# Conditioning with c's 18 columns stationary and the split weight moving, and prompt scores over 64 rows per head

## The chip, the core and the metric

One core of a Trainium2 chip runs the whole program in one launch. Its engines work side by side and meet only at semaphores: TensorE (PE in the profile, with its weight loads as PEld), VectorE (DVE), ScalarE (ACT), GpSimd (POOL) and SyncE (SP, which here only issues DMAs). The metric is the device time of one execution in microseconds (us); lower is better.

## The reference

The program is one layer of a streaming encoder over 512 prompt tokens (one sequence) and 8 sequences of 16 new tokens with 512 cached ones. What the change touches is the conditioning (six groups of 1024 values per sequence, nine sequences in all) and the stick-breaking scores of the prompt:

```python
ada = jax.nn.silu(c) @ w_ada + b_ada                 # c (B, 1024), w_ada (1024, 6144)
sh1, sc1, gt1, sh2, sc2, gt2 = jnp.split(ada[:, None, :], 6, axis=-1)
h = rmsnorm(x, g_mix_pre) * (1 + sc1) + sh1
sb_q, sb_k, sb_v, q_lat, ckv, krope = jnp.split(h @ w_in, IN_SPLITS, axis=-1)
...
def stick_breaking_block(q, k, v, q_pos, k_pos):     # 8 heads of 64
    z = jnp.einsum('bqhd,bkhd->bhqk', q, k).astype(jnp.float32) * (SB_HEAD_DIM ** -0.5)
    valid = k_pos[None, :] < q_pos[:, None]
    log_keep = jnp.where(valid, jax.nn.log_sigmoid(-z), 0.0)
    tail = lax.cumsum(log_keep, axis=3, reverse=True) - log_keep
    a = jnp.where(valid, jnp.exp(jax.nn.log_sigmoid(z) + tail), 0.0)
    return jnp.einsum('bhqk,bkhd->bqhd', a.astype(v.dtype), v)
...
x = x + gt1 * rmsnorm(merged @ w_out, g_mix_post)
h2 = rmsnorm(x, g_ffn_pre) * (1 + sc2) + sh2
x = x + gt2 * rmsnorm(peer(h2, ...), g_ffn_post)
```

## The kernel before

The program is written engine by engine: each phase is a function in which every engine has its own list of instructions, run in the order written, and the waits on semaphores are placed by hand. A barrier of all engines stands between two phases, so nothing of one phase runs beside another. Eight phases follow each other; the change touches the first three.

**First phase** (`phase_condition_and_project`). `w_ada` is 1024 by 6144. Its first 2048 columns (shift and scale of the mixing layer) are multiplied here, the other 4096 in the third phase. SP loads eight pieces of 1 MB, 256 columns by all 1024 rows each, into four buffers `wada`, then loads the five tiles of x behind the first four pieces and the first part of `w_in` (`win_raw`, 2 MB) behind the last. PE takes every 128x128 block of `w_ada` as the stationary operand, in float32, and moves c against it: nine columns `cT`, repeated to 99 so that the moving operand is wider (L385). So the result stands with model columns on partitions, as the modulation wants it. ACT meanwhile squares the five tiles of x (L297), loads the table for the square root, takes it, normalises two tiles (L306) and then rounds `win_raw` to the high half of a split weight (L338); DVE subtracts for the low half (L478). A product of split operands is three float32r matmuls: high by high, high by low, low by high. DVE then adds the bias (L486), turns the first tile into `hT` (L541, L543), ACT rounds it (L312), DVE subtracts (L504), and PE starts the projection (L417). From there on PE does 120 matmuls per group of 512 columns and is followed by ACT and DVE.

**Second phase** (`phase_latents`). Low-rank queries, keys and values. At its start POOL clears two buffers `qz` (L618) and copies the 64 rows of each head's queries into the half of its buffer (L624), the other half staying zero; ACT squares and DVE forms means (L740, L741) before PE's first work.

**Third phase** (`phase_prompt_attention`). Sixteen rounds: four query tiles of 128, and in each four pairs of heads; the keys of a round are 128, 256, 384 or 512 wide (`W(r)`). PE's order in a round is: transposes of the softmax weights `pr`, the latent-attention scores of the next round (L903, L905), the values over `pT`, the stick-breaking scores of the next round (L892, L894), sixteen stationary blocks of `w_ada` with 99 moving columns (L939), transposes of the stick-breaking weights (`t`, L915), and values over `aT` (L927). ACT turns the scores into a softplus in three passes (L846, L848, L850), DVE adds the positive part (L984), copies half of the transposed weights (`aT`, L972), scans twice (L1002), subtracts (L1004); ACT takes the exponential (L875). ACT copies the other half of `aT` (L866). The loads of `wada_b` have two buffers, each refilled when its round's matmuls are done. POOL has nothing to do.

The scores of a head multiply 128 rows, of which 64 are the zeros of `qz`. The accumulator of the sixteen rounds is one PSUM bank; at the end of the phase DVE adds the bias in one instruction (L1014) and forms the scale of the second half of the layer.

The rest (sample attention, output projection, expert keys, gates, experts) is some 1870 us and the same in both kernels.

## Time and profile before

| | us |
|---|---|
| time, three runs: median (lowest to highest) | 2322.91 (2314.93 to 2334.07) |
| profiled execution: span, first to last instruction | 2312.5 |
| first phase | 186.6 |
| second phase | 78.1 |
| third phase | 178.1 |
| the other five phases | 1869.7 |

The profile lists the profiled execution by its span alone; the fastest of the timed runs is 2.4 us above it. In the rows a name such as `PS<-aT,vt` is output and inputs, PS being the accumulator memory (PSUM); `x16` is a count of instructions; the bracket at a row's end is how long the engine was idle before it, and who ended that. A float32 matmul leaves two records, a float32r matmul one. PEclk is the granted TensorE clock as a share of 2.4 GHz.

### The profile page before, as it was taken

The numbers are of one execution on the slowest core, as the hardware profiler recorded it, in microseconds if no ns is written. First come the engines' busy times: TensorE is split into PE (matmuls) and PEld (weight loads), VectorE is DVE, ScalarE is ACT, GpSimd is POOL, SyncE is SP. The second block draws the span as 40 slices with busy tenths as digits, with TensorE's granted clock in tenths as the row PEclk, the third lists the DMA queues.
The fourth block names the chain that finished last, engine by engine and source line by source line (L and its number), as shares of the span: only waits on it lengthen the run. The fifth ranks groups of instructions, "written<-read, shape, count | busy, mean of one in ns | idle before, by whom it ended". The sixth has DMA issues, their size and how long they took to land.

```text
span 2312.5 us, 35072 instructions
## 1 busy us (share of the span) xinstructions
PE 2098.5 (91%) x12499; PEld 1832.8 (79%) x12499; DVE 1607.3 (70%) x3194; ACT 818.7 (35%) x1534; POOL 916.3 (40%) x684
## 2 busy tenths in 40 slices
PE   6997899788899996477799999999999999999997
PEld 6895587666765995366698899998899989989996
DVE  2423356343324899998688888888888888888887
ACT  2313245332233111499233333333334333333333
POOL 0001000000000234200676767776676767767773
PEclk9998999999999998699899999999999999999999
DMA  8211132324260000253999999999999999999995
GB/s 274 89 42 54 61 122 92 119 88 135 66 266 1 1 2 1 86 214 152 361 357 365 361 358 369 354 377 347 367 360 368 364 355 371 354 371 359 366 363 188
DMA packets 193926, 537.68 MB, mean 233 GB/s; under 512 B 19845, under 2 KB 76458, under 8 KB 191658
## 3 DMA queue, kind: packets, MB, share of 16 engines
q1 hardware_dynamic: 119808, 267.53, 32.4%
q0 software_dynamic: 73728, 268.47, 30.4%
q8 instruction: 45, 0.74, 0.1%
q10 hardware_dynamic: 298, 0.55, 0.1%
q14 instruction: 47, 0.39, 0.0%
HBM read 505.35 MB, written 31.15 MB: 232 GB/s over the span
## 4 chain that ended last, share of the span: by engine, by line
PE 45%; DVE 6%; DMA 5%; issue 2%; DVEq 1%; SPq 0%; POOL 0%; ACT 0%; POOLq 0%
PE PS L2200 20%; PE PS L2212 20%; PE PS L2189 4%; DMA u<-in_u_experts 4%; DVE second L1954 2%; DVE first L1953 1%; DVE first L1949 1%; PE PS L1970 1%; DMA gates<-stage 0%; DVE rows L2249 0%; DVE v_l L2290 0%; DVE vacc L2263 0%; POOL rows L1864 0%; DVEq L1954 0%; ACT uT_h L2124 0%
## 5 line engine op out<-in xcount | busy, mean ns | idle before, releaser
L1864 POOL DMA_INDIRECT rows<-in_v_experts,eidx x256 | 426.2, 1665 | 76.8 <-issue 70.5
L1864 POOL DMA_INDIRECT rows<-in_u_experts,eidx x256 | 274.1, 1071 | 207.3 <-POOLq L160 140.8
L2200 PE MATMUL PS<-h_hi,uT_h 128*128 128x384 f32 x1024 | 354.8, 346 | 0.0
L2200 PE MATMUL PS<-h_hi,uT_l 128*128 128x384 f32 x1024 | 344.5, 336 | 0.0
L2200 PE MATMUL PS<-h_lo,uT_h 128*128 128x384 f32 x1024 | 343.3, 335 | 0.0
L2263 DVE SCALAR_TENSOR_TENSOR vacc<-rows,egate,vacc 128x1024 f32<-128x1024 f32 x254 | 329.7, 1298 | 2.2
L2239 DVE TENSOR_TENSOR uT_l<-PS,uT_h 128x512 fp32r<-128x512 f32 x256 | 177.2, 692 | 199.4 <-ACT uT_h L2124 199.3
L2249 DVE SCALAR_TENSOR_TENSOR rows<-rows,htok 128x1024 f32<-128x1024 f32 x256 | 312.3, 1225 | 0.0
L2212 PE MATMUL PS<-v_h,a_h 128*128 128x512 f32 x768 | 311.5, 406 | 0.0
L2212 PE MATMUL PS<-v_l,a_h 128*128 128x512 f32 x768 | 300.7, 391 | 0.0
L2124 ACT ACTIVATE uT_h<-PS 128x512 fp32r<-128x512 f32 x256 | 153.4, 599 | 362.1 <-PE PS L2189 361.9
L2212 PE MATMUL PS<-v_h,a_l 128*128 128x512 f32 x768 | 238.5, 391 | 0.0
L2117 POOL TENSOR_TENSOR gl<-gl,gt 128x384 f32<-128x384 f32 x128 | 134.9, 1054 | 216.5 <-ACT gl L2168 216.4
L2200 PEld LDWEIGHTS PS<-h_lo,uT_h 128*128 128x128 f32 x1024 | 193.5, 189 | 0.0
L2200 PEld LDWEIGHTS PS<-h_hi,uT_h 128*128 128x128 f32 x1024 | 193.5, 189 | 0.0
L2200 PEld LDWEIGHTS PS<-h_hi,uT_l 128*128 128x128 f32 x1024 | 192.9, 188 | 0.0
L1637 POOL TENSOR_TENSOR hot<-hot,topf 128x4096 bf16<-128x4096 bf16 x4 | 28.4, 7099 | 406.3 <-DVE hot L1812 406.3
L2168 ACT ACTIVATE gl<-PS 128x384 f32<-128x384 f32 x128 | 62.9, 492 | 332.6 <-PE PS L2200 332.6
L2189 PE MATMUL PS<-const,u 128*128 128x128 f32 x1024 | 156.1, 275 | 19.6 <-DVE uT_l L2239 7.8
L2212 PEld LDWEIGHTS PS<-v_h,a_l 128*128 128x128 f32 x768 | 144.5, 188 | 31.5
L2212 PEld LDWEIGHTS PS<-v_l,a_h 128*128 128x128 f32 x768 | 145.1, 189 | 26.2
L2212 PEld LDWEIGHTS PS<-v_h,a_h 128*128 128x128 f32 x768 | 144.8, 189 | 26.4
(351 smaller groups left out, 3652.0 us busy)
## 6 DMA issues: line engine op xcount, KB each, us to landing
u<-in_u_experts SPq DMA_DIRECT2D x128, 512.0 KB, 7.6
vraw<-in_v_experts SPq DMA_DIRECT2D x128, 512.0 KB, 6.2
gt<-gates SPq DMA_DIRECT2D x32, 768.0 KB, 9.3
gates<-stage SPq DMA_DIRECT2D x5, 4096.0 KB, 11.5
wada_b<-in_w_ada SPq DMA_DIRECT2D x16, 1024.0 KB, 5.2
wada<-in_w_ada SPq DMA_DIRECT2D x8, 1024.0 KB, 10.1
kc<-in_cache_sb_k SPq DMA_DIRECT2D x8, 1024.0 KB, 8.1
vc<-in_cache_sb_v SPq DMA_DIRECT2D x8, 1024.0 KB, 5.5
```

The costliest lines, as they stand in the source:

```text
L1637: sync(pool.tensor_tensor(hot[:], hot[:], topf[t % 2][:].unsqueeze(3).broadcast_to((P, NQ, TOPK, TOPK)), ALU.mult))
L1864: pool.indirect_dma_start(out=rows[slot][:], out_offset=None, in_=A["u_experts" if kind == "u" else "v_experts"][0], in_offset=bass.Indire ...
L1954: dve.tensor_tensor(second[g][:], C["iota"].unsqueeze(1).broadcast_to((P, G, NKEYS)), sel[:, 1, bass.ds(token, G)].unsqueeze(2).broadcast_ ...
L2117: pool.tensor_tensor(act_by_block, act_by_block, gt[e][:, :, c, :], ALU.mult).then_inc(S["weighed"], 1)
L2124: act.activation(uT[q % 2][HI][:, 4 * b:4 * b + 4, :], PS[:, 0, :].rearrange("p (k n) -> p k n", k=4), ACT.Copy).then_inc(S["uT_hi"], 1)
L2168: act.activation(gl[q % 2][:], PS[:, 1, 0:DN], ACT.Gelu).then_inc(S["gelu"], 1)
L2189: mm = pe.transpose(PS[:, 0, j * P:(j + 1) * P], u[q % UR][:, k * P:(k + 1) * P], ident)
L2200: mm = pe.matmul(PS[:, 1, 0:DN], uT[q % 2][w][:, k, :], h[m][:, k, :], start=k == 0 and (w, m) == PASSES[0], stop=k == KD - 1 and (w, m) = ...
L2212: mm = pe.matmul(PS[:, 2 + 2 * t + b, :], a[q % 2][w][:, t * P:(t + 1) * P], v[q % 2][m][:, b * 512:(b + 1) * 512], start=fresh and (w, m) ...
L2239: dve.tensor_tensor(uT[q % 2][LO][:, 4 * b:4 * b + 4, :], PS[:, 0, :].rearrange("p (k n) -> p k n", k=4), uT[q % 2][HI][:, 4 * b:4 * b + 4 ...
L2249: dve.scalar_tensor_tensor(out=row[:], in0=row[:], scalar=1.0, in1=htok[:, t, :], op0=ALU.mult, op1=ALU.mult, accum_out=dots[:, t, j:j + 1 ...
L2263: dve.scalar_tensor_tensor(out=vacc[:, t, :], in0=row[:], scalar=egate[:, t, j:j + 1], in1=vacc[:, t, :], op0=ALU.mult, op1=ALU.add).then_ ...
```

## The change

Conditioning no longer takes `w_ada` as the stationary operand. c is split into a high and a low half (`cs`, 9 + 9 columns, float32r) and these 18 columns are stationary; the weight moves, itself split. So every piece of `w_ada` must first be split on the chip. In the first phase ACT rounds it (`upper_conditioning`) and DVE subtracts; there are eight half units of 512 rows by 512 columns, two split buffers of each half, and 64 matmuls of 512 moving columns instead of 128 of 99. In the third phase ACT rounds a piece in each round and POOL subtracts it in four instructions; there are 16 matmuls of 256 columns per round. The result stands with 18 rows on partitions, so it is copied to SBUF by ACT (`ada_row`, `ada_rows`), turned by 16 and 32 small transposes, and its two halves are added by DVE. In the first phase ACT's eight roundings now stand ahead of the squares of x, and DVE's low halves of `win_raw` behind the bias.

The stick-breaking scores take `qT` and `kT` on the 64 rows of the head, so `qz` goes, with POOL's clearing and copying in the second phase; both scores of a pair stand ahead of the two masks. The pieces of the third phase get three buffers, the first loaded in the second phase; results of both values share one PSUM bank, and DVE copies `osT` ahead of `pT`.

```diff
# first phase, ACT
+            def upper_conditioning(i):
+                act.wait_ge(wada_in[i % SLOTS_A], 16 * (i // SLOTS_A + 1))
+                if i >= 2:
+                    act.wait_ge(ada_psum, i - 1)
+                act.activation(wada_split[i % 2][HI][:], wada[i % SLOTS_A][:], ACT.Copy).then_inc(ada_hi, 1)
+
+            def conditioning_rows(n):
+                act.wait_ge(ada_psum, 2 * n + 2)
+                if n >= 2:
+                    act.wait_ge(ada_turned, n - 1)
+                act.activation(ada_row[n % 2][:], PS[0:2 * NC_, 2 + n % 2, :], ACT.Copy).then_inc(ada_rows, 1)
+
+            for i in range(NWA):
+                upper_conditioning(i)
+                if i % 2 == 0 and i:
+                    conditioning_rows(i // 2 - 1)
             for t in range(NT):
                 act.wait_ge(x_in[t], 16)
...
                 act.activation(junk[:], x[:, t, :], ACT.Square, accum_out=stat[:, 0, t:t + 1]).then_inc(x_sq, 1)
+                if t == 0:
+                    conditioning_rows(NU - 1)
...
# first phase, PE
             for i in range(NWA):
-                pe.wait_ge(wada_in[i % SLOTS_A], 16 * (i // SLOTS_A + 1))
-                for j in range(WA):
-                    m = i * WA + j
-                    for k in range(KD):
-                        mm = pe.matmul(PS[:, 2, m * NC_:(m + COPIES) * NC_], wada[i % SLOTS_A][:, k, j * P:(j + 1) * P],
-                                       cT[:, k, :].unsqueeze(1).broadcast_to((P, COPIES, NC_)), start=k == 0, stop=k == KD - 1)
+                n = i // 2
+                if i % 2 == 0 and n >= 2:
+                    pe.wait_ge(ada_rows, n - 1)
+                pe.wait_ge(ada_lo, i + 1)
+                for k in range(KH):
+                    for w in (HI, LO):
+                        mm = pe.matmul(PS[0:2 * NC_, 2 + n % 2, :], cs[:, i % 2 * KH + k, :], wada_split[i % 2][w][:, k, :],
+                                       start=i % 2 == 0 and k == 0 and w == HI, stop=i % 2 == 1 and k == KH - 1 and w == LO)
                 mm.then_inc(ada_psum, 1)
+                if i % 2 == 0 and n:
+                    turn_rows(n - 1)
+            turn_rows(NU - 1)
...
# first phase, DVE
+            for i in range(NWA):
+                dve.wait_ge(ada_hi, i + 1)
+                dve.tensor_tensor(wada_split[i % 2][LO][:], wada[i % SLOTS_A][:], wada_split[i % 2][HI][:], ALU.subtract).then_inc(ada_lo, 1)
...
-            lower_columns(0, 0)
-            lower_columns(0, 1)
-            dve.wait_ge(ada_psum, NWA)
+            dve.wait_ge(ada_turned, NU)
...
             dve.wait_ge(ada_ready, 3)
+            lower_columns(0, 0)
+            lower_columns(0, 1)
...
# second phase, POOL
-            for j in range(2):
-                pool.memset(qz[j][:], 0.0).then_inc(qz_ready, 1)
-            pool.wait_ge(qz_ready, 2)
-            for j in range(2):
-                own = slice(j * HD, (j + 1) * HD)
-                if j:
-                    pool.wait_ge(qz_ready, 3)
-                pool.tensor_copy(qz[j][own], qT[own, :, 0:SEQ]).then_inc(qz_ready, 1)
...
# third phase, POOL
-            pass
+            for r in range(R):
+                pool.wait_ge(S["ada_hi"], r + 1)
+                for n in range(PIECES):
+                    ks = slice(n * KD // PIECES, (n + 1) * KD // PIECES)
+                    pool.tensor_tensor(wada_lo[r % NW][:, ks, :], wada[r % NW][:, ks, :], wada_hi[r % 2][:, ks, :], ALU.subtract
+                                       ).then_inc(S["ada_lo"], 1)
...
# third phase, ACT, at the end of a round
                 transposed(r, aT, "aT_psum", "aT0", "os_psum")
+                act.wait_ge(S["ada_psum"], r + 1)
+                act.activation(ada_rows[:, 2 * r * P:2 * (r + 1) * P], PS[0:2 * NC_, 7, 0:2 * P], ACT.Copy).then_inc(S["ada_row"], 1)
                 if r + 1 < R:
                     transposed(r + 1, pT, "mT_psum", "mT0", "om_psum")
+                if r + 2 < R:
+                    upper_conditioning(r + 2)
...
# third phase, PE
-                    pe.matmul(PS[:, j, 0:W(r)], qz[j][:, hp, i * P:(i + 1) * P], kT[:, hp, 0:W(r)], start=True, stop=False)
+                    own = slice(j * HD, (j + 1) * HD)
+                    pe.matmul(PS[:, j, 0:W(r)], qT[own, hp, i * P:(i + 1) * P], kT[own, hp, 0:W(r)], start=True, stop=False)
+                for j in range(2):
                     mm = pe.matmul(PS[:, j, i * P:(i + 1) * P], ident, C["drop"], start=False, stop=True)
...
             def conditioning(r):
-                pe.wait_ge(wada_in[r % 2], 16 * (r // 2 + 1))
+                pe.wait_ge(S["ada_lo"], PIECES * (r + 1))
                 if r:
-                    pe.wait_ge(S["os_out"], r)
-                for j in range(2):
-                    m = 2 * r + j
-                    for k in range(KD):
-                        mm = pe.matmul(PS[:, 6, P + m * NC_:P + (m + COPIES) * NC_], wada[r % 2][:, k, j * P:(j + 1) * P],
-                                       cT[:, k, :].unsqueeze(1).broadcast_to((P, COPIES, NC_)), start=k == 0, stop=k == KD - 1)
+                    pe.wait_ge(S["ada_row"], r)
+                for k in range(KD):
+                    for w in (wada_hi[r % 2], wada_lo[r % NW]):
+                        mm = pe.matmul(PS[0:2 * NC_, 7, 0:2 * P], cs[:, k, :], w[:, k, :],
+                                       start=k == 0 and w is wada_hi[r % 2], stop=k == KD - 1 and w is wada_lo[r % NW])
...
# third phase, PE, last round
+                if r == R - 1:
+                    turn_conditioning(range(NREST - 2), R - 1)
                 transposes(r, t2, "a_ready", r + 1, (("mT0", r + 1), ("mT1", r + 1)), "aT_psum")
-                values(r, vt, aT, ("aT0", "aT1"), "os_out", 6, "os_psum")
+                values(r, vt, aT, ("aT0", "aT1", "om_out"), 0, "os_psum")
+            turn_conditioning(range(NREST - 2, NREST), R)
```

At the start of the program, ACT's row before (from the exponential of c to the rounding of `win_raw`):

```order
L292 ACTIVATE cexp<-PS 128x72
L297 ACTIVATE junk,stat<-x 128x1024 x5
L299 ACT_TABLE_LOAD
L299 ACTIVATE stat<-stat 128x5
L306 ACTIVATE xn_68<-x,stat 128x1024
L306 ACTIVATE xn_69<-x,stat 128x1024
L338 ACTIVATE win_h_60<-win_raw 128x2048 x2
```

and the same engine after, from the sixth of the eight roundings on (`wada_h` is the high half of a piece, `ada_row` the copied result):

```order
L305 ACTIVATE wada_h_70<-wada_65 128x2048
L305 ACTIVATE wada_h_68<-wada_66 128x2048
L311 ACTIVATE ada_row_72<-PS 18x512
L305 ACTIVATE wada_h_70<-wada_67 128x2048
L321 ACTIVATE junk,stat<-x 128x1024
L311 ACTIVATE ada_row_73<-PS 18x512
L321 ACTIVATE junk,stat<-x 128x1024 x4
L325 ACT_TABLE_LOAD
L325 ACTIVATE stat<-stat 128x5
L332 ACTIVATE xn_75<-x,stat 128x1024
L332 ACTIVATE xn_76<-x,stat 128x1024
L364 ACTIVATE win_h_60<-win_raw 128x2048 x2
```

The squares, the root and the two normalised tiles now stand behind the last rounding, and the last copied result between the first square and the other four.

In the third phase, a round of ACT before (`t` is the stick-breaking score in work, `pr` the softmax weight, `aT` and `pT` their transposes):

```order
L875 ACTIVATE t_1838<-t_1838 128x2x128
L858 ACTIVATE pr,stat<-PS,stat 128x128 x2
L846 ACTIVATE t_1837<-PS 128x2x128
L848 ACTIVATE t_1837<-t_1837 128x2x128
L850 ACTIVATE t_1837<-t_1837 128x2x128
L880 ACTIVATE omT<-PS 128x128
L866 ACTIVATE aT<-PS 128x128
L866 ACTIVATE pT<-PS 128x128
```

and after:

```order
L940 ACTIVATE t_1853<-t_1853 128x2x128
L914 ACTIVATE pr,stat<-PS,stat 128x128 x2
L902 ACTIVATE t_1852<-PS 128x2x128
L904 ACTIVATE t_1852<-t_1852 128x2x128
L906 ACTIVATE t_1852<-t_1852 128x2x128
L945 ACTIVATE omT<-PS 128x128
L922 ACTIVATE aT<-PS 128x128
L948 ACTIVATE ada_rows<-PS 18x256
L922 ACTIVATE pT<-PS 128x128
L930 ACTIVATE wada_bh_1857<-wada_b_1351 128x2048
```

Two instructions are added: the copy of the result between the two copied transposes, and the rounding of a piece at the round's end.

POOL's row of the second and third phase before (the third phase has none):

```order
L616 MEMSET krpad 128x5x64
L618 MEMSET qz_1330 128x2048
L618 MEMSET qz_1331 128x2048
L624 COPY qz_1330<-qT 64x2048
L624 COPY qz_1331<-qT 64x2048
```

and after, with the first three rounds of the third phase (the branches and ISA rows are the change of phase):

```order
L673 MEMSET krpad 128x5x64
L655 UNCONDITIONAL_BRANCH
L158 ISA
L886 UNCONDITIONAL_BRANCH
L892 ISA
L892 TENSOR_TENSOR wada_bl_1859<-wada_b_1349,wada_bh_1857 128x512 x4
L892 TENSOR_TENSOR wada_bl_1860<-wada_b_1350,wada_bh_1858 128x512 x4
L892 TENSOR_TENSOR wada_bl_1861<-wada_b_1351,wada_bh_1857 128x512 x4
```

POOL's work moves from the start of the second phase into all sixteen rounds of the third, as 64 instructions of two SBUF inputs each.

## Rows read from the trace of the kernel before

**Rows 1.** Phases: length, busy us of PE, PEld, DVE, ACT, POOL, clock, DMA.

```profile
0.00:186.60 186.60, 160.91 (x990) 149.18 (x990) 50.70 (x58) 42.92 (x45) 0.21 (x5) 0.97 0.37 125
186.60:264.68 78.08, 59.56 (x226) 33.02 (x226) 25.15 (x64) 26.60 (x56) 7.63 (x5) 0.89 0.12 40
264.68:442.80 178.12, 161.00 (x1248) 136.89 (x1248) 97.08 (x195) 82.30 (x177) 0.00 (x0) 0.98 0.29 95
```

**Rows 2.** Timeline of the first phase's start: start, length, what [idle before].

```profile
11.86 31.66 PE L385 MATMUL PS<-cT,wada 128*128 128x99 f32 x256 [1.51 <-DVE cT L468]
...
19.89 1.06 ACT L297 ACTIVATE junk<-x 128x1024 f32<-128x1024 f32 x1 [9.27 <-DMA x<-in_x_prompt]
...
27.95 2.19 ACT L306 ACTIVATE xn<-x,stat 128x1024 f32<-128x1024 f32 x2 [0.26 <-DVE stat L474]
...
43.19 3.71 ACT L338 ACTIVATE win_h<-win_raw 128x2048 fp32r<-128x2048 f32 x2 [13.05 <-DMA win_raw<-in_w_in]
...
45.14 4.49 DVE L478 TENSOR_TENSOR win_l<-win_raw,win_h 128x2048 fp32r<-128x2048 f32 x2 [17.22 <-ACT win_h L338]
...
50.38 0.69 DVE L541 TENSOR_TENSOR hT<-PS,coef 128x512 f32<-128x512 f32 x1
...
55.53 0.80 PE L417 MATMUL PS<-win_h,hin_hi 128*128 128x512 f32 x1 [10.27 <-DVE hin_lo L504]
```

**Rows 3.** DMA in the second half of the conditioning loads.

```profile
26.00:40.00 14.00, 14.00 (x126) 13.89 (x125) 0.36 (x2) 3.85 (x6) 0.00 (x0) 1.00 1.07 357
```

**Rows 4.** Timeline of the first phase's end: 24 float32r matmuls of 320 columns between two evacuations.

```profile
160.48 0.49 DVE L527 TENSOR_SCALAR qT<-PS 128x320 f32<-128x320 f32 x1 [3.01 <-PE PS L452]
164.00 0.49 DVE L527 TENSOR_SCALAR qT<-PS 128x320 f32<-128x320 f32 x1 [3.03 <-PE PS L452]
```

**Rows 5.** Timeline of the second phase's start.

```profile
190.51 3.84 POOL L624 COPY qz<-qT 64x2048 f32<-64x2048 f32 x2
...
192.57 1.81 DVE L740 TENSOR_SCALAR stat<-stat 128x5 f32<-128x5 f32 x1 [6.96 <-ACT junk L632]
194.29 0.16 DVE L741 TENSOR_SCALAR stat<-stat 128x5 f32<-128x5 f32 x1
```

**Rows 6.** PE in a round of 512 keys.

```profile
408.81 3.71 PE L939 MATMUL PS<-cT,wada_b 128*128 128x99 f32 x32
412.35 1.04 PE L915 MATMUL PS<-const,t 128*128 128x128 f32 x8
414.22 1.55 PE L927 MATMUL PS<-aT,vt 128*64 128x128 f32 x16 [0.83 <-ACT aT L866]
...
420.40 1.12 PE L892 MATMUL PS<-kT,qz 128*128 128x512 f32 x2
```

**Rows 7.** DVE in the same round.

```profile
412.24 1.23 DVE L984 SCALAR_TENSOR_TENSOR t<-PS,t 128x1024 f32<-128x1024 f32 x1 [3.08 <-ACT t L850]
413.43 0.69 DVE L972 COPY aT<-PS 128x512 f32<-128x512 f32 x1
```

**Rows 8.** Waits of the third phase: us in total, times, longest.

```profile
DVE aT L972 <- PE PS L915: 21.1, 12, 6.1
```

**Rows 9.** A round of 128 keys.

```profile
290.10 3.71 PE L939 MATMUL PS<-cT,wada_b 128*128 128x99 f32 x32
...
294.06 0.29 DVE L972 COPY aT<-PS 128x128 f32<-128x128 f32 x1 [2.03 <-PE PS L915]
```

**Rows 10.** Durations in the experts' phase (ns min/median/max), where POOL and DVE meet.

```profile
L2117 POOL TENSOR_TENSOR gl<-gl,gt x128: 1006/1021/1603, 1119.9 to 2290.5; 128x384 f32<-128x384 f32 x128
...
L2249 DVE SCALAR_TENSOR_TENSOR rows<-rows,htok x256: 1209/1216/2435, 1108.3 to 2219.9; 128x1024 f32<-128x1024 f32 x128
...
L2239 DVE TENSOR_TENSOR uT_l<-PS,uT_h x256: 678/692/696, 1102.6 to 2282.2; 128x512 fp32r<-128x512 f32 x128
```

**Rows 11.** The clock around the first round of the third phase.

```profile
266.70:269.02 2.32, 0.04 (x1) 0.00 (x0) 1.25 (x5) 1.51 (x7) 0.00 (x0) 1.00 1.04 364
...
273.70:276.80 3.10, 3.10 (x17) 3.10 (x16) 0.42 (x1) 1.38 (x4) 0.00 (x0) 0.50 0.00 0
```

More of the change, by code:

```diff
@@ L186, in phase_condition_and_project @@
     sb, sem, PS, ident = (env[k] for k in ("sb", "sem", "PS", "ident"))
[L187 removed]
+    const, vecT, adaT, coef, stat, cs, x, hT = (env[k] for k in ("const", "vecT", "adaT", "coef", "stat", "cs", "x", "hT"))
     GROUPS = [(SBW, SBW), (2 * SBW, SBW), (3 * SBW, LAT // 2), (3 * SBW + LAT // 2, LAT // 2), (0, SBW)]
@@ L543, in modulate, with conditioning_columns @@
     dve.tensor_tensor(dst, dst, h, ALU.add).then_inc(done, 1)
+def conditioning_columns(A, r):
+    c0 = (2 * KD + 2 * r) * P
+    return A["w_ada"][0].rearrange("(k p) m -> p k m", p=P)[:, :, c0:c0 + 2 * P]
 def phase_latents(nc, A, env):
@@ L562, in phase_latents @@
     wukT = sb("wukT", 123.5, [HD, H, CK, P])
-    qz = [sb(f"qz{j}", 46 + 8 * j, [P, SBW // P, SEQ]) for j in range(2)]
+    wada = [sb(f"wada_b{i}", at, [P, KD, 2 * P]) for i, at in enumerate((171, 66, 123.5))]
+    wada_in = [nc.alloc_semaphore(f"pa_wada_in{i}") for i in range(len(wada))]
     krpad = sb("krpad", 10, [P, NT, QK])
@@ L797, in phase_prompt_attention @@
     sb, sem, PS, C, ident = (env[k] for k in ("sb", "sem", "PS", "C", "ident"))
-    stat, qz, kT, vt, qmT, kmT, vm = (env[k] for k in ("stat", "qz", "kT", "vt", "qmT", "kmT", "vm"))
+    stat, qT, kT, vt, qmT, kmT, vm = (env[k] for k in ("stat", "qT", "kT", "vt", "qmT", "kmT", "vm"))
     osT = sb("osT", 135, [P, SBW // P, N])
@@ L827, in _ @@
         def _(sp):
-            for r in range(R):
-                if r >= 2:
-                    sp.wait_ge(S["ada_psum"], r - 1)
-                c0 = (2 * KD + 2 * r) * P
-                sp.dma_start(wada[r % 2][:], A["w_ada"][0].rearrange("(k p) m -> p k m", p=P)[:, :, c0:c0 + 2 * P]).then_inc(wada_in[r % 2], 16)
+            for r in range(1, R):
+                if r >= NW:
+                    sp.wait_ge(S["ada_psum"], r - NW + 1)
+                sp.dma_start(wada[r % NW][:], conditioning_columns(A, r)).then_inc(wada_in[r % NW], 16)
         @block.gpsimd
         def _(pool):
-            pass
+            for r in range(R):
[4 more added lines that the diff above has]
+                                       ).then_inc(S["ada_lo"], 1)
         @block.scalar
@@ L916, in transposes, with values @@
                 mm.then_inc(S[done], 1)
-            def values(r, v, wT, need, free, bank, done):
+            def values(r, v, wT, need, col, done):
                 i, hp = ROUNDS[r]
@@ L1011, in _ @@
             attended(R - 1)
-            dve.wait_ge(S["ada_psum"], R)
-            dve.tensor_tensor(adaT[:, 2 * KD:NM, :], rest.rearrange("p (m c) -> p m c", c=NC_),
-                              vecT[:, 2 * KD:NM].unsqueeze(2).broadcast_to((P, NREST, NC_)), ALU.add).then_inc(S["ada_ready"], 1)
+            dve.wait_ge(S["ada_turned"], 2)
+            halves = PS[:, 2:4, 0:2 * KD * 2 * NC_].rearrange("p b (m s c) -> p b m s c", s=2, c=NC_)
+            rest = adaT[:, 2 * KD:NM, :].rearrange("p (b m) c -> p b m c", b=2)
+            bias = vecT[:, 2 * KD:NM].rearrange("p (b m) -> p b m", b=2)
+            for b in range(2):
+                dve.tensor_tensor(rest[:, b], halves[:, b, :, 0, :], bias[:, b].unsqueeze(2).broadcast_to((P, 2 * KD, NC_)), ALU.add
+                                  ).then_inc(S["ada_step"], 1)
+            dve.wait_ge(S["ada_step"], 2)
+            for b in range(2):
+                dve.tensor_tensor(rest[:, b], rest[:, b], halves[:, b, :, 1, :], ALU.add).then_inc(S["ada_step"], 1)
+            dve.wait_ge(S["ada_step"], 4)
+            dve.sem_inc(S["ada_ready"], 1)
             dve.wait_ge(S["ada_ready"], 1)
```

84 lines of the change are left out of this document (59 added, 25 removed).

## The prediction

> **What bounds the kernel now.** I read the phases' windows first, then the timeline of each place the diff touches, then the waits of the third phase. PE is busy 161 of 187 us in the first phase, 161 of 178 in the third [rows 1]. The five later phases are not touched, so everything happens within 443 us of a span of 2312.5.
>
> In the first phase PE multiplies `w_ada` from 11.86 to 43.5 us without a gap, while the loads run at 357 GB/s [rows 2, 3]. The reader should see that ACT squares x at 19.89 and has normalised two tiles by 30.1, long before it needs `win_raw`, and then sits idle 13 us until that lands at 43.19; from there a chain through ACT, DVE, ACT, DVE leads to PE's start at 55.53, 12.3 us later [rows 2]. That arrival starts the chain; the conditioning itself ends just in time.
>
> In the third phase a round of 512 keys is balanced: PE's conditioning takes 3.54 us (408.81 to 412.35), then the transposes, and it waits 0.83 us for `aT` [rows 6]. DVE, meanwhile, has waited for ACT's softplus, adds from 412.24 to 413.47 and copies `aT` at 413.43 at once [rows 7]: both routes end together. In a round of 128 keys DVE sits idle 2.03 us until PE's transposes are there [rows 9]: there PE alone is late. Over the phase DVE waits 21.1 us for those transposes, of which one wait of 6.1 is the end of the phase, so 15 us over 11 waits [rows 8].
>
> **First phase, the change's cost.** PE's 128 float32 matmuls (31.66 us) become 64 float32r ones of 512 columns. 24 of 320 columns take 3.52 us [rows 4], 0.147 each, so 0.235 for 512 by proportion and 15.0 us in all. This was not what set the end, so it returns nothing by itself. What sets it now is the order of ACT. The same bytes are loaded: 1.05 MB at 357 GB/s is 2.9 us a piece, 5.9 us for `win_raw`, so the last piece lands near 37.3 if `win_raw` still lands at 43.2. Its rounding has the size of one of `win_raw`'s (3.71 for two, 1.86), its subtraction 2.25 (4.49 for two) [rows 2], its eight matmuls 1.9, or 3.75 at half the clock. The two split buffers tie these: two pieces per 1.86 + 2.25 + 1.9 to 3.75 and about 0.3 of hand-overs, 3.2 to 4.1 us a piece against 2.9 for the load; that puts the last rounding at 37.3 to 39. Then, on ACT in order: rounding to 39.2 to 40.9; one square; a wait for the last piece's product (subtraction and matmuls, to 43.4 to 47) and its copy, which I take as 0.6 (DVE's copy of 128x512 from PSUM is 0.69 [rows 7]), so 44 to 47.6; the other squares, the table, the root. From the first square to the normalised tiles were 8.06 us (19.89 to 27.95), less one square of 1.06, 7.0; two tiles 2.19 [rows 2]. So `win_raw` is rounded at 53.2 to 56.8 and not at 43.19, 10.0 to 13.6 us later. DVE's bias steps between its last low half (49.63) and the first tile (50.38) are done before, which gives back 0.75. PE starts 9.3 to 12.9 us later, and I take **+11**. Nothing hides it: projections follow PE to the phase's end. If ACT's late steps were no later than `win_raw`, this term would be -1.
>
> **Second phase.** `stat` of 128x5 takes DVE 1.81 us where the next instruction of the same kind takes 0.16, and it ends when POOL's second copy does (190.51 + 3.84 = 194.35) [rows 5]. The copies are gone, so 1.65 us comes back: **-1.65**. The first load of the third phase's pieces is queued on SP ahead of outputs that nobody here waits for: nothing.
>
> **Third phase, gain.** 16 matmuls of 256 columns are 16 x 0.117 (3.52/24, by 256/320) = 1.88 us instead of 3.54: 1.66 a round, 26.6 in sixteen. But a round gains no more than DVE waited: full in the four rounds of 128 keys, nothing in those of 512; the bound is the 15 us of rows 8. The scores on 64 rows: a matmul of 512 keys is a pair of records of 1.12 us, of which 0.17 lies under the next, as with conditioning (3.71 recorded, 3.54 to the next) [rows 6]: 0.95. If the second head runs beside the first, a round saves that at 512 keys and a quarter of it at 128, 9.5 us in sixteen rounds; if behind it, nothing. Values over `aT`, whose two heads write different halves of the accumulator's partitions, take 16 records in 1.55 us, 0.097 each, where conditioning takes 0.116 [rows 6], so different parts of the array overlap somewhat. I take less than half, 4.
>
> The Trainium skill, TensorEngine Tiling (Key Properties and Theoretical Speedup), says that tiles of the array run in parallel, up to twice as fast for a contraction of 64, and that a switch of the tiling drains the engine. The trace agrees in part, for columns (0.097 against 0.116 us). By it the scores alone would give 9.5, and the sum would be 5 us lower.
>
> ACT takes some back: a rounding of 1.86 and a copy of about 0.4 (0.6 above, of half the columns) per round, in front of the exponential and the next softmax. Of 15 + 4 I keep **-8** (bounds 0 and -24.5). The turning at the end, 30 small transposes ahead of the last round's and two behind it, with three more DVE steps, I bound by nothing and by 0.13 us a transpose (1.04 for eight [rows 6]): **+2** (0 to 4).
>
> **Third phase, loss.** POOL gets 64 subtractions of 128x512. 128x384 took 1.02 [rows 10], so 1.36 each, 87 us in 178: busy half of the time. What that does to DVE the rows show three ways. A tensor_scalar from SBUF waited out a whole copy of POOL [rows 5]. An instruction with two SBUF inputs takes 1.22 and at worst 2.44, just when POOL's own worst is 1.60 against 1.02; one with a PSUM input never stretched (0.68 to 0.70 in 256) [rows 10]. In a round six DVE instructions are of the first two kinds: the scale of the peak, two scalings of `pr`, two scans with `ones`, and the reciprocal, 96 in all. Met half of the time, for half a piece (0.68): 96 x 0.5 x 0.68 = 33 us of DVE's waiting. Scans and peak lie on the loop, the scalings hardly; in rounds of 512 keys POOL is done before the scans. I take half, **+16**, between 0 and 33.
>
> The Trainium skill, SBUF — State Buffer (SBUF: two separate sides), calls the pair of ports that DVE and GpSimd share an exclusive lock for a whole instruction. The 1.81 us agree; by it all six kinds wait as long as a piece lasts, which is the upper end, 17 us more than the sum.
>
> **Clock.** With conditioning halved PE idles about 2.5 us in a round of 512 keys instead of 0.83. Once in this phase it idled so: 2.3 us of idleness from 266.7 on, and by 273.7 the granted clock is 0.50, the 1.2 GHz level [rows 11]. That stretch of 3.1 us at half the clock does 1.6 us less of PE's work. The eight rounds of 384 and 512 keys will have gaps near that. I take three falls, **+5** (0 to 13).
>
> **Sum.** +11 - 1.65 - 8 + 2 + 16 + 5 = +24.4. The span is 2312.5 and the fastest run 2314.93, the median 2322.91; I add to the median: **2347**.
>
> **Rivals.**
> 1. DVE and POOL do not meet: POOL's pieces fall where DVE waits for others. For it: rounds of 512 keys, where POOL is done in time. Against it: the 1.81 us of rows 5. The third phase is then -8 + 2, no loss of clock: 2322.9 + 9.4 - 6 = 2326. Chance 0.2.
> 2. They meet at every turn and the clock falls in most rounds: 25 for the contention and 12 for the clock instead of 16 and 5: 2347 + 16 = 2363. For it: the wait of rows 5 lasted as long as the copy; against it: six of some fourteen DVE instructions of a round are of the kind that waits. Chance 0.2. The Trainium skill's lock, above, would make this the case.
> 3. Faster: PE alone bounds every round. Place: the wait for `aT`; price: all 26.6 + 9.5 us saved, no contention, with +2 of the end. 2322.9 + 9.4 - 34.1 = 2298. It decides as soon as more than 9.4 us of the cut reach the rounds' period, against what rows 6 and 7 show of balanced routes. Chance 0.04.
> 4. The change does not do what it says: matmuls with 18 stationary columns cost as much as those of 128. Nothing in the trace has so few columns. Conditioning stays at 3.5 a round, PE stays full: the gain falls to 4, the clock holds: 2346. Chance 0.06; its time is the forecast's.
>
> **How the numbers follow.** The forecast has 0.5. Its own range is 2337 to 2357 (first phase +9.3 to +12.9, contention 8 to 24). One per cent, about what a measurement here can tell from no change, is 23 us: 2346 is the line, and the forecast lies on it. Slower by over 1%: half of the forecast (0.25), rival 2 (0.18), a little of rival 4 (0.03): 0.46. Faster by over 1% only with rival 3: 0.03. Within: 0.51. The range reaches to rival 1 and takes in most of rival 2: 2322 to 2364.
>
> **What would show it.** Right: in the first phase the first square of x starts after 37 us, `win_raw` is rounded after 50, PE projects from 64 to 68. The instruction of 1.81 us takes 0.16. In the third phase conditioning takes under 2 us a round; scans or `stat` stretch by up to 1.4 us, beside POOL; rounds of 128 keys are no shorter, those of 512 near 13.5; a clock of 0.5 within rounds. Wrong: squares that start early; scans of unchanged length; a third phase under 172 us; or a conditioning that waits for POOL's low half.

## The result, and the profile after

The changed kernel takes 2326.86 us (median of 20 runs, 2319.22 to 2337.83), the one before 2320.41 (20 runs, 2313.77 to 2334.07): a ratio of 1.0032, 95% interval 1.0019 to 1.0045, or 6.5 us more. I had forecast 24.4 more.

The profiled execution after has a span of 2332.6 us. Its first three phases, in the view and columns of [rows 1]:

```profile
0.00:195.53 195.53, 152.52 (x814) 127.58 (x814) 69.55 (x69) 59.65 (x57) 0.20 (x4) 0.95 0.34 120
195.53:271.46 75.93, 59.06 (x226) 33.13 (x226) 23.50 (x64) 26.55 (x56) 0.36 (x1) 0.91 0.17 55
271.46:456.90 185.44, 145.01 (x1024) 110.78 (x1024) 128.44 (x198) 111.29 (x209) 81.25 (x64) 0.89 0.26 86
```

Against [rows 1]: +8.9, -2.1 and +7.3 us, 14.1 together. The reader is to see that in the third phase PE is busy 145 us and not 161, and its granted clock 0.89 and not 0.98: there is less for PE to do, and it does it at a lower clock.

The start of the first phase after, as a timeline (start, length, idle before and who ended it):

```profile
36.72 1.89 ACT L305 ACTIVATE wada_h<-wada 128x2048 fp32r<-128x2048 f32 x1
38.52 1.04 ACT L321 ACTIVATE junk<-x 128x1024 f32<-128x1024 f32 x1
52.27 3.69 ACT L364 ACTIVATE win_h<-win_raw 128x2048 fp32r<-128x2048 f32 x2
63.82 0.79 PE L456 MATMUL PS<-win_h,hin_hi 128*128 128x512 f32 x1 [9.05 <-DVE hin_lo L554]
```

The last rounding, then the first square at 38.5 (19.89 before, [rows 2]), `win_raw` rounded at 52.3 and not at 43.2, PE projecting at 63.8 and not at 55.5.

The third phase by lines, POOL and four groups of DVE: busy us, mean ns, then idle time before them. First after:

```profile
L892 POOL TENSOR_TENSOR wada_bl<-wada_b,wada_bh 128x512 fp32r<-128x512 f32 x64 | 81.2, 1301 | 160.8 <-ACT wada_bh L930 160.8
L1060 DVE TENSOR_SCALAR pr<-pr,stat 128x128 f32<-128x128 f32 (+3 forms) x32 | 34.2, 1110 | 0.6
L1081 DVE TENSOR_TENSOR_SCAN t<-const,t 128x128 f32<-128x128 f32 (+3 forms) x32 | 28.0, 914 | 0.0
L1063 DVE SCALAR_TENSOR_TENSOR t<-PS,t 128x256 f32<-128x256 f32 (+3 forms) x16 | 13.1, 817 | 4.9 <-ACT t L906 4.8
L1044 DVE TENSOR_SCALAR stat<-stat 128x2 f32<-128x2 f32 x16 | 8.3, 521 | 0.6
```

Then the same four groups of DVE in the kernel before:

```profile
L1002 DVE TENSOR_TENSOR_SCAN t<-const,t 128x128 f32<-128x128 f32 (+3 forms) x32 | 24.5, 807 | 0.0
L984 DVE SCALAR_TENSOR_TENSOR t<-PS,t 128x256 f32<-128x256 f32 (+3 forms) x16 | 13.2, 825 | 28.7 <-ACT t L850 28.7
L981 DVE TENSOR_SCALAR pr<-pr,stat 128x128 f32<-128x128 f32 (+3 forms) x32 | 10.9, 384 | 0.6
L965 DVE TENSOR_SCALAR stat<-stat 128x2 f32<-128x2 f32 x16 | 2.7, 170 | 0.6
```

DVE's instructions are stretched by 32.4 us: the scalings of `pr` by 23.3, the scale of the peak by 5.6, the scans by 3.5 (in the first rounds only); the sum, which reads PSUM, by nothing. In the right-hand column the sum's wait for ACT's softplus shrinks from 28.7 to 4.8: most of the stretch went into time in which DVE had waited. The waits of the phase (us in total, times, longest) say where the rest went. After:

```profile
PE PS L998 <- DVE aT L1051: 28.4, 13, 3.0
```

Before, PE waited for the same operand mostly by ACT's half of it:

```profile
PE PS L927 <- ACT aT L866: 9.8, 15, 0.9
PE PS L927 <- DVE aT L972: 0.5, 1, 0.5
```

One such place, in a round of 256 keys (POOL, DVE and PE in order of time):

```profile
305.25 5.08 POOL L892 TENSOR_TENSOR wada_bl<-wada_b,wada_bh 128x512 fp32r<-128x512 f32 x4 [3.53 <-ACT wada_bh L930]
...
306.63 2.59 DVE L1060 TENSOR_SCALAR pr<-pr,stat 128x256 f32<-128x256 f32 x2
...
309.14 0.68 DVE L1063 SCALAR_TENSOR_TENSOR t<-PS,t 128x512 f32<-128x512 f32 x1
309.74 0.28 DVE L1051 COPY aT<-PS 128x128 f32<-128x128 f32 x1
...
310.11 0.52 PE L998 MATMUL PS<-aT,vt 128*64 128x128 f32 x4 [2.01 <-DVE aT L1051]
```

Two scalings that had taken 0.7 us together take 2.6, since each waits for a piece of POOL's; the sum and the copy of `aT` queue behind them, and PE idles 2 us. What follows on PE, by windows:

```profile
310.34:313.76 3.42, 3.42 (x15) 2.84 (x12) 2.34 (x5) 2.04 (x2) 0.00 (x0) 0.50 0.61 214
313.76:320.58 6.82, 4.87 (x46) 3.72 (x45) 5.32 (x8) 4.20 (x12) 5.04 (x4) 1.00 0.21 65
```

For 3.4 us PE works at 1.2 GHz (the 0.50 in the row). Eight rounds have such a fall. From one conditioning to the next, each of these eight is 1.05 to 1.4 us longer than its counterpart before; of the seven others six are 0.4 to 1.6 us shorter and the last is 0.2 longer.

### The profile page after: what moved, and what is told of

Same layout as the page of the kernel before. It is cut to its first block, busy times and chain, and to the rows that moved or that the text cites. A ratio compares the mean times of both kernels' runs of the same rounds, so it can differ in the third digit from the quotient of the medians.

```text
span 2332.6 us, 34430 instructions
## 1 busy us (share of the span) xinstructions
PE 2073.1 (89%) x12099; PEld 1784.7 (77%) x12099; DVE 1654.4 (71%) x3208; ACT 863.3 (37%) x1578; POOL 988.9 (42%) x744
## 4 chain that ended last, share of the span: by engine, by line
PE 45%; DVE 6%; DMA 5%; issue 2%; DVEq 1%; SPq 0%; POOL 0%; ACT 0%; POOLq 0%
PE PS L2288 20%; PE PS L2300 20%; PE PS L2277 4%; DMA u<-in_u_experts 4%; DVE second L2042 2%; DVE first L2041 1%; DVE first L2037 1%; PE PS L2058 0%; DMA gates<-stage 0%; DVE vacc L2351 0%; DVE v_l L2378 0%; DVE rows L2337 0%; POOL rows L1952 0%; DVEq L2042 0%; ACT uT_h L2212 0%
## 5 line engine op out<-in xcount | busy, mean ns | idle before, releaser
L2277 PE MATMUL PS<-const,u 128*128 128x128 f32 x1024 | 156.3, 275 | 24.3 <-DMA u<-in_u_experts 11.7
L2277 PEld LDWEIGHTS PS<-const,u 128*128 128x128 f32 x1024 | 126.9, 141 | 50.1 <-issue 16.8
## 6 DMA issues: line engine op xcount, KB each, us to landing
wada<-in_w_ada SPq DMA_DIRECT2D x8, 1024.0 KB, 10.3
```

What stands on the lines that cost most here:

```text
L2277: mm = pe.transpose(PS[:, 0, j * P:(j + 1) * P], u[q % UR][:, k * P:(k + 1) * P], ident)
```

## The experiments

Thirteen runs; 6 and 7 repeat the two kernels, 11 repeats 10. The phases are those of each one's profiled execution, in us; a dash where the edit doesn't reach them. "Ratio" is to runs of the kernel before that were timed beside it. The profiles have noise of their own: the first phase took 193.9 to 197.8 us in the eight profiles that have the changed kernel's instructions there, and 186.6 to 187.5 in the four that have those of before.

| kernel | first | second | third | median | ratio (95%) |
|---|---|---|---|---|---|
| before | 186.6 | 78.1 | 178.1 | 2320.41 | |
| after | 195.5 | 75.9 | 185.4 | 2326.86 | 1.0032 (1.0019 to 1.0045) |
| 1 filling, 16 matmuls | - | - | 192.9 | 2338.18 | 1.0094 (1.0058 to 1.013) |
| 2 POOL nearly idle | - | - | 171.9 | 2315.51 | 0.9983 (0.9964 to 1.0002) |
| 3 `aT` ahead of the sum | - | - | 170.9 | 2320.3 | 1.0003 (0.9982 to 1.0025) |
| 4 POOL later | - | - | 182.3 | 2330.27 | 1.004 (1.002 to 1.006) |
| 5 filling, 8 matmuls | - | - | 176.0 | 2320.19 | 0.9996 (0.9978 to 1.0015) |
| 6 after, again | 195.8 | 76.0 | 185.3 | 2325.4 | 1.0013 (0.9995 to 1.003) |
| 7 before, again | 187.1 | 80.8 | 179.7 | 2320.36 | 0.9996 (0.9976 to 1.0016) |
| 8 POOL nearly idle, filling of 8 | - | - | 172.1 | 2313.9 | 0.9974 (0.9956 to 0.9992) |
| 9 both orders changed | 187.6 | - | 173.6 | 2312.46 | 0.9972 (0.9954 to 0.9991) |
| 10 scores alone | - | 76.2 | 172.8 | 2307.89 | 0.9946 (0.9925 to 0.9966) |
| 11 scores alone, again | - | 76.3 | 172.8 | 2309.0 | 0.9961 (0.9947 to 0.9975) |
| 12 low half on DVE | 189.7 | 76.2 | 185.6 | 2322.47 | 1.0015 (0.9997 to 1.0033) |
| 13 low half on DVE, earlier | 190.3 | 76.2 | 161.8 | 2297.97 | 0.9912 (0.9897 to 0.9926) |

**1. Filling PE's idle time.**

```diff
                 transposes(r, t2, "a_ready", ...)
+                for _ in range(16):
+                    pe.matmul(PS[HD:P, 7, 0:P], ident[:, HD:P], ident, start=True, stop=True)
                 values(r, vt, aT, ...)
```

> The changed kernel, with 16 matmuls of 64x128 on PE that nobody reads, behind the transposes of t in each round, where PE waits 2.0 to 3.0 us for DVE's copy of aT in 13 of 16 rounds. Theory (the clock): the eight falls of the granted clock to 0.50 inside the rounds come from these idle stretches, and each makes its round about 2 us longer; with the stretches filled no fall is left behind the second round, the rounds with falls become as short as the others, and the third phase goes from 185.4 to 167 to 171 us. Rival (the wait): the rounds are set by DVE's late copy of aT, whatever the clock; then PE's idle time is filled but the third phase stays at 182 to 188 us.

A miss of my own: the phase grew to 192.9. In its timeline the filling alone outlasts the wait:

```profile
446.20 3.38 PE L1033 MATMUL PS<-const 128*64 128x128 f32 x29
...
449.32 0.32 PE L998 MATMUL PS<-aT,vt 128*64 128x128 f32 x1
449.42 0.27 PE L1033 MATMUL PS<-const 128*64 128x128 f32 x1
```

A float32 matmul leaves two records, so 16 are 32 records and 3.5 us. No fall is left behind the second round, as the theory has it, but the time tells nothing between the theories; experiment 5 repeats it at half the size.

**2. POOL nearly idle.**

```diff
-                    pool.tensor_tensor(wada_lo[r % NW][:, ks, :], ...
+                    cols = slice(0, 2 * P if r < NW else 4)
+                    pool.tensor_tensor(wada_lo[r % NW][:, ks, cols], ...
```

> The changed kernel with POOL's subtractions cut from 512 to 8 columns each from the fourth round on, and the high half multiplied twice there (the low half's product is left out). Theory (POOL beside DVE): the scalings of pr go back from 34.2 to 11 to 13 us in the phase, the wait for aT from 28.4 to under 12, few falls of the clock are left, and the third phase takes 162 to 168 us. Rival (ACT: its rounding and its copy of the result stand in front of the exponential and make everything behind it late): PE still waits over 20 us for aT, and the phase stays over 176 us.

So from the fourth round on the kernel leaves out the low half's product. The phase fell to 171.9, but not for the whole reason that the theory gave. The scalings are short again; the wait for `aT` is not gone. From the phase by lines:

```profile
L1061 DVE TENSOR_SCALAR pr<-pr,stat 128x128 f32<-128x128 f32 (+3 forms) x32 | 14.2, 486 | 0.6
```

And from its waits:

```profile
DVE t L1064 <- ACT t L907: 22.8, 14, 2.4
PE PS L999 <- DVE aT L1052: 22.3, 13, 2.6
```

Without POOL's pieces DVE waits for the softplus again (22.8), and the copy of `aT`, written behind the sum, still makes PE wait 22.3. So PE's wait comes in the main from DVE's order, once conditioning is short; POOL's stretch fills a wait that was there. Three falls of the clock were left, in place of eight.

**3. `aT` ahead of the sum.** DVE's copy of `aT` moves in front of the instruction that waits for the softplus.

```diff
+                if r:
+                    transposed(r - 1, aT, "aT_psum", "aT1", "os_psum")
                 dve.wait_ge(S["soft2"], r + 1)
                 dve.scalar_tensor_tensor(out=t1[:, :, 0:w], ...
...
                 if r + 1 < R:
                     weights(r + 1)
-                transposed(r, aT, "aT_psum", "aT1", "os_psum")
+                else:
+                    transposed(r, aT, "aT_psum", "aT1", "os_psum")
```

> The changed kernel with DVE's copy of aT ahead of its sum of the positive part, not behind it. Theory (the order on DVE sets PE's wait): the transposes are there when DVE has scaled pr, so the copy comes 1.2 us earlier in a round of 512 keys and 0.6 in one of 256, PE's wait for aT falls from 28.4 to 10 to 18 us, at most four falls of the clock are left, and the third phase takes 168 to 177 us. Rival: the scans, behind the copy, start that much later and the loop runs over them; then the phase stays at 183 to 188 us.

As the theory had it: 170.9. POOL's work and its stretching are still there (the scalings take 34.3 us), and yet the phase is 14.5 us shorter:

```profile
PE PS L998 <- DVE aT L1051: 9.5, 7, 1.8
```

Not all of that wait is gone: PE's waits for DVE's `pT` grew from 4.2 to 11.7 us and those for ACT's half of `aT` from 1.7 to 8.7, so the three together fall from 34.3 to 29.9 only. But they are split into shorter ones (2.6 at most), and one fall of the clock is left in place of eight. At the price of a fall that experiments 5 and 8 give, most of the 14.5 us is the clock.

**4. POOL later.**

```diff
                 pool.wait_ge(S["ada_hi"], r + 1)
+                pool.wait_ge(S["p_ready"], 2 * (r + 1))
```

> The changed kernel with POOL waiting, before each piece, until DVE has scaled the pr of the same round. Theory (DVE and POOL exclude each other in instructions that read SBUF alone, whichever they are): pr's scalings go back from 34.2 to about 11 us, and the scans, which then lie beside POOL, grow from 28.0 to 45 to 60; the scans lie on the loop, so the third phase is no shorter, 183 to 198 us. Rival (the scans pass between POOL's pieces, or only the scalings suffer): the scans stay under 35 us and the phase falls to 168 to 175 us.

```profile
L1082 DVE TENSOR_TENSOR_SCAN t<-const,t 128x128 f32<-128x128 f32 (+3 forms) x32 | 43.4, 1393 | 0.0
...
L1061 DVE TENSOR_SCALAR pr<-pr,stat 128x128 f32<-128x128 f32 (+3 forms) x32 | 10.9, 384 | 0.6
```

The stretch moved from the scalings to the scans, just under the 45 to 60 expected, and the phase is 182.3, just under the 183. Scans are not spared; they only were not beside POOL. Beside it they are dearer than the scalings: from the fourth round on the rounds take 9.2 us more than in experiment 2, with the clock falling in the same two of them.

**5. Filling, half as much.** Eight matmuls in place of sixteen.

> The changed kernel with 8 matmuls of 64x128 that nobody reads behind the transposes of t: 16 of them took 3.5 us, longer than the wait that they were to fill; 8 should take 1.75. Theory (the clock): no fall of the granted clock is left behind the second round and the third phase takes 167 to 172 us instead of 185.4. Rival (the wait for aT sets the rounds at any clock): 182 to 188 us.

```profile
269.67:445.69 176.02, 161.18 (x1280) 128.57 (x1280) 130.41 (x198) 111.14 (x210) 81.76 (x65) 0.96 0.28 91
```

Neither: 176.0. No fall is left behind the second round, and the eight rounds that had one are shorter by 1.0 to 2.0 us, as the clock theory says, 12.9 together; but in others the filling overran the wait by up to 1.1. Only idle time was filled, and the phase is 9.4 us shorter: the clock is a cost of its own.

**6. After, again.**

> The changed kernel itself, profiled a second time: its profiled execution had a third phase of 185.4 us with eight falls of the clock inside the rounds and took 2334.4 us, where the median of its runs is 2326.9. Theory (whether a stretch of idleness of 2 us lets the clock fall differs from execution to execution): other rounds have the falls, fewer than eight, and the third phase takes 170 to 182 us, each fall 2 us. Rival (the program fixes them): the same eight rounds, 184 to 187 us. The first phase stays at 195 to 198 in both.

The rival held: the phase is 185.3, no round differs by more than 0.1 us from the first profile, and the same eight rounds have the falls. That it is the program alone which fixes them does not follow; see the last section.

**7. Before, again.**

> The kernel before, profiled a second time: its profiled execution lies at the fast end of its runs (2314.93, median 2320.4), that of the changed kernel at the slow end. Theory: the first three phases repeat within 1 us (186.6, 78.1, 178.2), as those of the changed kernel did, and what varies lies behind them, in the experts' phase; then the change costs 14 us in the first three phases in every execution and the medians hide part of it. Rival: the third phase of before varies too (other falls of the clock, 180 to 186 us), and the median of before contains it.

Neither as written: the first phase repeats to 0.5 us and the third to 1.6, with no fall inside its later rounds, but the second is 2.7 longer, so a part of the variation does lie in the first three phases. By which of the two executions of each kernel one takes, the first three phases of after exceed those of before by 9.4 to 14.3 us.

**8. POOL nearly idle and filling of 8.** The edits of 2 and 5 together.

> POOL's subtractions cut to 8 columns from the fourth round on (the low half's product is left out there, the high half multiplied twice) and the 8 matmuls that nobody reads behind the transposes of t: no contention in rounds 4 to 16 and no fall of the clock. The third phase was 176.0 us with the filling alone and 171.9 without POOL's work alone, which still had three falls. Theory (POOL's cost at a steady clock is a third of what I forecast, since DVE's own wait for the softplus covers most of the stretched scalings): 168 to 172 us, so contention costs 4 to 8. Rival (contention costs 16 as forecast, and the gain is larger than 8): 158 to 163 us.

```profile
270.09:442.22 172.13, 159.83 (x1280) 128.41 (x1280) 104.28 (x198) 110.83 (x209) 23.98 (x64) 0.96 0.29 93
```

172.1, the theory's upper end. At a steady clock, and with the filling in PE's idle time, POOL beside DVE costs 176.0 - 172.1 = 3.9 us: 0.8 in the fourth round, 0.5 to 0.8 in each of 384 keys, nothing in those of 512. The filling may hide a part: without it, the rounds of after exceed those of experiment 2 by 13.8 us from the fourth on, with five falls more, which leaves 4 to 6 at 1.6 to 1.9 a fall. Against experiment 2 the two rounds of 512 keys that had a fall are 1.6 us shorter: the price of one fall.

**9. Both orders changed.** Experiment 3's order, and in the first phase the squares between the roundings, the root behind the seventh (DVE's steps for it move along), the last copied result behind the normalised tiles:

```diff
+            SQUARES = {3: (0, 1), 4: (2,), 5: (3, 4)}
             for i in range(NWA):
                 upper_conditioning(i)
                 ...
+                for t in SQUARES.get(i, ()):
+                    square(t)
```

> The changed kernel with two orders changed: in the first phase ACT squares the tiles of x between the roundings (behind the fourth, fifth and sixth) and takes the root behind the seventh; in the third DVE copies aT ahead of the sum. Theory: win_raw is rounded at 43 to 46 us and not at 52.27, PE projects from 55 to 58, the first phase takes 186 to 189 us, the third 168 to 174, and the kernel is 8 to 16 us faster than the one before. Rival: the squares delay the roundings, PE's conditioning ends later by as much, and the first phase stays over 192; then the kernel is no faster than the one before by more than 5.

```profile
44.17 3.69 ACT L367 ACTIVATE win_h<-win_raw 128x2048 fp32r<-128x2048 f32 x2
...
55.72 0.79 PE L460 MATMUL PS<-win_h,hin_hi 128*128 128x512 f32 x1 [9.09 <-DVE hin_lo L559]
```

`win_raw` is rounded at 44.2, PE projects at 55.7, and the first phase is 187.6: the order was nearly the whole loss there. The same instructions took 189.7 and 190.3 in experiments 12 and 13, so 2 to 3 us of it vary, and what the order gives back is 5 to 8 of the 8.9. By the ratio the kernel is 0.3% faster than before, 6 to 7 us, which is short of the 8 expected.

**10 and 11. The scores alone**, in the kernel before, with its conditioning.

> The kernel before with the scores alone changed: 64 rows per head, both scores ahead of the masks, no padded queries; its conditioning stays. Theory (rounds with long conditioning gain what PE saves): a pair of scores at 512 keys takes 1.1 us instead of 2.0, as in the profile of the changed kernel, the second phase loses 2 us, the third takes 169 to 174 us, and PE's wait for aT stays under 15 us. Rival (both routes are balanced, the saving becomes PE's wait for aT, which doubles): the third phase takes 176 to 180 us.

> The kernel before with the scores alone changed, once more, beside the last version on one chip, since it had only four timed runs. If those were typical: 0.993 to 0.996 of before, the third phase 172 to 174 us. If they were lucky ones, 0.996 to 0.999: the phases gained 7 us of 2312 (5.4 and 1.8), which is 0.997.

The theory held; the ratio of the second run lies between its two cases. The third phase is 5.4 us shorter, about 0.2 a round at 128 and 256 keys, 0.44 at 384, 0.65 at 512. PE's row of a round of 512 keys, first scores and masks, then conditioning:

```profile
414.07 1.13 PE L883 MATMUL PS<-kT,qT 64*128 64x512 f32 x4
415.13 0.71 PE L885 MATMUL PS<-const 128*128 128x128 f32 x4
415.68 1.03 PE L930 MATMUL PS<-cT,wada_b 128*128 128x99 f32 x8
```

Four records in 1.13, where one head's two took 1.12 [rows 6]: the two heads run side by side, wholly. From the first score to conditioning it is 1.61 us and was 2.27 (420.40 to 422.67). This half of the change by itself is 0.4 to 0.5% faster than the kernel before, and so faster than the whole change.

**12. Low half on DVE.** Experiment 9 with POOL's subtraction given to DVE in two instructions, the first behind the scale of the peak, the second behind the copy of `aT`.

> The version with both orders changed, with the low half of each piece of the third phase taken by DVE in two instructions and POOL left without work: one while DVE waits for the exponentials, one behind the copy of aT. DVE pays 16 x 2.3 = 37 us and gets back the 32 by which its instructions were stretched. Theory (DVE's own subtraction lies in its waits for ACT, 20 us before the reciprocal and up to 23 before the sum): the scalings go back to 11 us, the third phase takes 166 to 172 us instead of 173.6. Rival (DVE becomes the bound of the short rounds): the phase takes 174 to 182.

Neither: 185.6, beyond even the rival's 182, and not for its reason, as experiment 13 shows. DVE's wait for the transposes over the phase, and DVE in a round of 512 keys:

```profile
DVE aT L1051 <- PE PS L986: 43.4, 16, 8.2
...
430.82 0.69 DVE L1051 COPY aT<-PS 128x512 f32<-128x512 f32 x1 [2.20 <-PE PS L986]
...
431.43 1.22 DVE L1056 TENSOR_TENSOR wada_bl<-wada_b,wada_bh 128x1024 fp32r<-128x1024 f32 x1
```

DVE waits 2.2 us for the transposes with work in hand that stands behind them.

**13. The second subtraction ahead of the copy.**

```diff
+                lower_conditioning(r, 1)
                 if r:
                     transposed(r - 1, aT, "aT_psum", "aT1", "os_psum")
-                lower_conditioning(r, 1)
```

> As the version with the low half on DVE, but its second instruction ahead of the copy of aT: there DVE had waited 43.4 us for the transposes in 16 rounds, 2.2 in one of 512 keys, and then had 1.22 us of subtraction still before it. Theory (the order was at fault, not DVE's load): that wait falls by about 1.2 a round to 22 to 28 us, PE's wait for pT from 26.8 to under 12, and the third phase from 185.6 to 166 to 172. Rival (DVE is the bound): 178 to 186.

```profile
266.49:428.33 161.84, 133.61 (x1024) 101.98 (x1024) 132.47 (x230) 111.85 (x209) 0.00 (x0) 0.96 0.31 98
...
DVE aT L1051 <- PE PS L986: 17.8, 12, 8.1
```

161.8, below what I expected. DVE's wait for the transposes falls from 43.4 to 17.8, PE's for `pT` from 26.8 to 10.1. DVE is busy 132.5 us, more than the 128.4 of after, and the phase is 23.6 us shorter; all but the last of the rounds beat those of before, by 0.9 to 2.1 us. The order is not the whole of the 23.8 us between 12 and 13: 12 has five falls of the clock inside the phase, 13 one. At 0.9912 of before it is the fastest of all: 20 us below the 2318.07 of before timed beside it.

## Why the prediction was wrong

The sign was right, and the time lies in the range. The size was not: 24.4 us forecast, 6.5 measured by the medians. In the profiled executions the three phases give 14.1, so 10.3 of the miss can be followed by terms: contention was put about 12 too high, the gain 5 too low, the first phase 2 too high, and the clock 9 too low, which made up for most of the contention. The other 7.6 lie between these two profiles and the medians.

**First phase, +11: right in its steps, a little too large.** Measured +8.9 (186.6 to 195.5). Each step came in the order in which it was put: first square behind the last rounding, `win_raw` rounded at 52.3 (53.2 to 56.8 forecast), PE's start 8.3 us later (9.3 to 12.9). The chain was about 1 us faster than my lower bounds throughout. Experiments 9, 12 and 13 give most of it back by the order alone.

**Second phase, -1.65: right.** -2.1 (-4.9 against the second profile of before); the instruction of 1.81 us takes 0.17.

**Third phase, gain of 8: too small.** Conditioning takes 16 x 0.117 as worked out, and the scores give 5.4 alone, where I took 4 of 9.5. The sum of the gain can be read with POOL and clock taken out: experiment 2 has 171.9 with three falls, so some 167 without them (1.6 each). That is 11 below before, with the turning in it that I put at +2: a gain of about 11 where the sum had 6. It is an estimate, since the first three rounds still have POOL's work.

**Contention, +16: the step that failed.** Its mechanism was there: scalings, peak and scans, which read SBUF alone, waited for pieces of POOL's, 32.4 us in all where I had worked out 33; those with a PSUM input did not. That the two totals agree is in part luck: I had spread the meetings evenly over six kinds of instruction, and the sixth, the reciprocal, never stretched (0.17 us in all sixteen rounds, with pieces of POOL's running beside it too).

What failed is the half that I took of it, as if half of the stretch fell on the loop. "Scans and peak lie on the loop, the scalings hardly" holds for scans and scalings; but of the stretch the scans took only 3.5 us (unchanged in 13 of 16 rounds, the sign of being wrong that I had named), the peak 5.6 and the scalings 23.3, since POOL's pieces lay beside them. Behind the scalings on DVE stands an instruction that had waited 28.7 us for the softplus, and that wait took in 23.9 us. At a steady clock the contention costs 3.9 us (experiment 8), or 4 to 6 without the filling; where the stretch falls on the scans, it costs 9.2 (experiment 4).

I had the row that says so: DVE's sum had waited 3.08 us in the round of [rows 7]. I read it for the balance of the routes, and did not ask beside which instructions POOL would run and what stood behind them. Nor does a small price mean that POOL is cheap to have there: without the filling its absence shortens the phase by 13.5 (experiment 2), since five of the falls go with it.

The Trainium skill, SBUF — State Buffer (SBUF: two separate sides), has GpSimd and those DVE instructions that run in a 2-port performance mode or have two SBUF inputs exclude each other for a whole instruction. The trace agrees: a scaling of 256 columns goes from 0.35 to over 1.3 us, POOL's piece being 1.30. My "all six kinds" read it too widely, as the reciprocal shows. I drew a rival at the upper end of the cost from it; the rule gives the stretch, and the time depends on what the stretched instruction had behind it.

**Clock, +5: too small.** Eight falls where I took three. With the idle time filled the phase is 9.4 us shorter although the filling overran; at 1.6 to 1.9 each, eight are 13 to 15 us, at the bound that I had drawn (13). I expected falls in rounds of 384 and 512 keys; five of the eight came in rounds of 128 and 256. Together -11 + 4 + 14 = +7, where +7.3 was measured; but this is no independent proof, since the -11 was itself read from experiment 2 with the price of a fall.

**Rival 1** (the two do not meet) has nearly the measured time, 2326, but not its events: they met in every round, and the clock cost what contention did not.

**From the phases to the medians.** In the profiled executions the first three phases cost 9.4 to 14.3 us, the medians differ by 6.5. Behind the third phase the same instructions took 1869 to 1876 us in the four profiles of the two kernels, and 1864 to 1876 in all fifteen, more than the gap. Whether the medians hide some microseconds or these profiles show some too many stays open.

## What to carry to other kernels

When an instruction gets longer, look at what stands behind it on its own engine: a wait there takes the lengthening in, and the price is only what is left over. When an engine's work is cut, its order must be looked at again on the engines that feed it: here a copy behind one wait turned the saved PE time into idle time, the idle time into a lower clock, and a moved line gave back 14 us of the profiled phase (the median of that kernel is 7 us lower, so some of it may not be there in every execution). Work lent to an idle engine is not free if the two exclude each other; placed in the right waits of DVE, 39 us of its own subtraction beat 81 us of POOL's.

## What the runs showed that was not expected

The falls of the clock came in the same eight rounds in two executions of the changed kernel (310.34 and 310.76 us, 399.09 and 399.51), where the phase began 0.4 us apart. But experiments 3 and 9 have the same instructions in the third phase, and there the profiles differ by one fall: experiment 9 has one more at 329.94 us, its round takes 10.8 us and not 9.4, and its phase 173.6 and not 170.9. So the program of the phase alone does not fix them. Nor does the length of one wait: rounds without a fall had waits of the same size (2.12 until 362.75, 2.46 until 427.72). What decides it no run here shows.

PE worked on two products at once where they write different halves of the accumulator's partitions: in experiment 1 the values of one head (449.32) start among the last filling matmuls (449.42), which write the other 64 partitions, and the records of both start 0.05 to 0.06 us apart, where the filling alone starts one every 0.11.
